# Four tiles of the residual stream in DRAM while a seventh expert's gate and up weights stand in their place

## The chip, the core and the metric

The kernel runs on one core of a Trainium2 chip. Its engines are TensorE (PE, with its weight loads listed as PEld), VectorE (DVE), ScalarE (ACT), GpSimd (POOL) and SyncE (SP, which issues most of the DMA transfers; POOL issues the gathers and scatters). Sixteen DMA engines move the data. The metric is the device time of one execution in microseconds (us); the time before is 1137.75 us, the median of three runs.

## The reference, cut to what matters

Two layers of a streaming encoder for 512 prompt rows and 64 sample rows of width 1024, 576 rows in all. Each layer has a mixer and then a mixture of experts; each adds to the residual stream x. The part that the change touches is the mixture:

```python
def hier_moe(h, w_rg, w_re, w_gate, w_up, w_down):      # h: rmsnorm of x
    ...                                                  # top expert group, then the top 2 of its 8 experts
    return routed_experts(xt, expert_id, gates, w_gate, w_up, w_down)

    def expert_block(args):                              # inside routed_experts: one expert e, its rows xb
        xb, e = args
        return (jax.nn.silu(xb @ w_gate[e]) * (xb @ w_up[e])) @ w_down[e]
...
        xp = xp + hier_moe(rmsnorm(xp, norm_ffn[layer]), ...)   # x is needed again only here
```

There are 32 experts in each layer, and each has 1 MB of gate, 1 MB of up and 1 MB of down weights in 32-bit floats. All 32 are loaded in each layer. The residual x is not read between the norm ahead of the experts and the sum behind them.

## The kernel before, in words

Rows stand in five tiles, four of 128 rows and one of 64, in the buffer `x` (`x[:, j, :]`, 4 KB per row). Layer 0 has an attention and pooling mixer, layer 1 a gated MLP. Ahead of the experts of a layer, each tile is normalized into `mid` and stored to `h_rows` in DRAM (`store_rows`, L373 to L376); routing then gives each expert 64 slots, and POOL gathers the rows of `h_rows` for two experts at a time. Such two experts are a *pair*: 16 pairs per layer (`PAIRS`), 128 slots each.

For pair i PE turns the gathered rows (L1301), multiplies them with the gate and up weights of both experts (`up`, L1602, 32 matmuls), turns the hidden rows and multiplies with the down weights (`down`, L1615, 16 matmuls). POOL scatters the result to `y_rows`. Behind all pairs, `combine` loads `y_rows` (L426) and DVE adds its rows, times their gates, to x (L1234, L1236). Rows beyond an expert's 64 slots go to overflow pairs that run after pair 15 (`npairs`; SP's loads for them are L411 and L414). In the profiled execution layer 1 has one of them and layer 0 none.

Weights stand in three places for pairs: `wgu[0]` and `wgu[1]` in `ring`, and `wgu[2]` in `dw`, the buffer of the dense weights. Each holds gate and up of two experts. Before PE starts on pair 0, SP has issued loads for pairs 0 and 1 and for one expert of pair 2; the other expert of pair 2 waits until the gathers of pairs 0 and 1 have landed (`s_xg`, L420). From then on a slot is refilled when PE is through with it, in SP's program order: `gu(i, b, used)` waits until `used` pairs have had their gate and up products (`s_gud`), `dn(i, b, used)` until `used` pairs have had their down products (`s_dd`).

- `gu(3, 0, 1)`: pair 3 into slot 0, once pair 0 is through; `gu(4, 1, 2)`: pair 4 into slot 1, once pair 1 is through
- in a loop, `gu(5, 0, 4)`, `gu(6, 1, 5)`, `gu(7, 0, 6)` and so on: pair 5 into slot 0 once pair 3 (the fourth) is through, then one pair for each that PE ends
- slot 2 (`dw`) serves pair 2 alone

SP issues in program order; a wait holds all that stands behind it. In layer 0, SP issues the dense weights 7 and 8 of the next mixer (`dense(7)`, `dense(8)`, 2 MB each into the halves of `dw`) right behind the last expert weights; ACT splits weights 8 into a high and a low part (`split(8)`) after the first gated-MLP product of the next layer.

Of the kernel before, what the change touches and what calls it, by code (L numbers as in the profile page):

```python
# [95 lines left out]
def build(nc, a, out):  # L96

    es = ExitStack()
    with es:
# [5 lines left out]

        h_rows = [dram(f"h_rows{l}", [T, D]) for l in range(2)]
        y_rows = [dram(f"y_rows{l}", [2 * T, D]) for l in range(2)]


        x = sb("x", [P, NT, D])  # L110
# [54 lines left out]
        wgu = [ring[:, 12288 * b:12288 * b + 8192].rearrange("p (e w c n) -> p e w c n", e=2, w=2, c=C) for b in range(2)]  # L165

        wgu.append(dw[:, :, :, :].rearrange("p e c n -> p (e c n)").rearrange("p (e w c n) -> p e w c n", e=2, w=2, c=C))
        wdn = [ring[:, 12288 * b + 8192:12288 * b + 12288].rearrange("p (e c n) -> p e c n", e=2, c=2) for b in range(2)]

        wdn.append(hT[:, :, :].rearrange("p c t -> p (c t)")[:, 0:4096].rearrange("p (e c n) -> p e c n", e=2, c=2))  # L170
# [117 lines left out]
        s_sg, s_hh, s_ht2 = sem("silu_done"), sem("hidden"), sem("hidden_turned")  # L288
        s_hte, s_dd, s_yea, s_yed = sem("hiddenT"), sem("down_done"), sem("y_by_act"), sem("y_by_dve")
        s_moe = [sem(f"moe_done{l}") for l in L2]  # L290
        s_cl = [sem(f"y_loaded{j}") for j in range(NT)]
        s_cry, o_cry, o_fr = ([sem(f"{n}{l}") for l in L2] for n in ("carried", "ov_carried", "ov_rows_out"))

# [38 lines left out]
        def _(sp):  # L332
# [29 lines left out]
            def gate_ups(l, e0, dst, signal, ks=(0, 1)):  # L362
                for k in ks:
                    for i, w in enumerate(("moe_w_gate", "moe_w_up")):
                        sp.dma_start(dst[:, k, i], a[w][l, bass.ds(e0 + k, 1)]  # L365
                                     .rearrange("e (p c) n -> p (e c) n", c=C)).then_inc(signal, 16)
# [6 lines left out]
            def store_rows(n, l, tiles=range(NT)):  # L373
                for j in tiles:
                    sp.wait_ge(s_h, NT * n + j + 1)
                    sp.dma_start(h_rows[l][T0[j]:T0[j] + ROWS[j], :], row(n, j)[0:ROWS[j], :]).then_inc(s_hst[j % 2], 16)  # L376

            def experts(l):

                def gu(i, b, used):  # L380
                    sp.wait_ge(s_gud, used + PAIRS * l)
                    gate_ups(l, 2 * i, wgu[b], s_wgu[l][b])

                def dn(i, b, used):
                    sp.wait_ge(s_dd, used + PAIRS * l)
                    downs(l, 2 * i, wdn[b], s_wd[l][b])

                gu(3, 0, 1)
                dn(3, 0, 1)
                gu(4, 1, 2)  # L390
                dn(4, 1, 2)
                with sp.Fori(2, PAIRS // 2 - 1) as r:
                    gu(2 * r + 1, 0, 2 * r)
                    dn(2 * r + 1, 0, 2 * r)
                    gu(2 * r + 2, 1, 2 * r + 1)
                    dn(2 * r + 2, 1, 2 * r + 1)
                gu(PAIRS - 1, 0, PAIRS - 2)
                dn(PAIRS - 1, 0, PAIRS - 2)
                if l == 0:
                    for q in (7, 8):  # L400
                        dense(q)

                sp.wait_ge(s_ovf, l + 1)
                npairs = sp.value_load(ovf[0:1, NOV + 1:NOV + 2], min_val=0, max_val=NOV // 2)
                with sp.If(npairs > 0):
                    with sp.Fori(0, npairs) as m:
                        sp.wait_ge(o_d[l], m + 1)
                        es_ = [sp.value_load(ovf[0:1, bass.ds(2 * m + k, 1)], min_val=0, max_val=NE - 1) for k in range(2)]
                        for k, e in enumerate(es_):
                            for i, w in enumerate(("moe_w_gate", "moe_w_up")):  # L410
                                sp.dma_start(wgu[1][:, k, i], a[w][l, bass.ds(e, 1)]  # L411
                                             .rearrange("e (p c) n -> p (e c) n", c=C)).then_inc(o_wgu[l], 16)
                        for k, e in enumerate(es_):
                            sp.dma_start(wdn[1][:, k], a["moe_w_down"][l, bass.ds(e, 1)]  # L414
                                         .rearrange("e (p c) n -> p (e c) n", c=2)).then_inc(o_wd[l], 16)
                with sp.Else():
                    pass

            def third_pair(l, k):
                sp.wait_ge(s_dwf, 6 * (l + 1) + 1 - k)  # L420
                gate_ups(l, 4, wgu[2], s_wgu[l][2], (k,))

            def combine(l):
                sp.wait_ge(s_moe[l], 1)
                for j in range(NT):
                    sp.dma_start(cb[0:ROWS[j], j], y_rows[l][2 * T0[j]:2 * (T0[j] + ROWS[j]), :]  # L426
                                 .rearrange("(p k) n -> p k n", k=2)).then_inc(s_cl[j], 16)

            sp.dma_start(x[:, 0, :], a["x_prompt"][0, 0:P, :]).then_inc(s_xl[0], 16)
            load_gain(0)  # L430
# [28 lines left out]
            for o, lo, w in ((2, OK_, 256), (3, OV, 256), (4, OKI, 64)):  # L459
# [1 line left out]
                sp.dma_start(dst.rearrange("(j p) n -> p j n", p=P), R[:, 0:4, lo:lo + w]).then_inc(s_kvo, 16)  # L461
                dst = out[o + 4][0, 0] if o == 4 else out[o + 4][0, 0].rearrange("t h d -> t (h d)")
                sp.dma_start(dst, R[0:TS, 4, lo:lo + w]).then_inc(s_kvo, 16)
            store_rows(1, 0, range(0, 3))
            sp.wait_ge(s_pv, NU)
            downs(0, 2, wdn[1], s_wd[0][1])
            store_rows(1, 0, range(3, 4))
            sp.wait_ge(s_ops, 2 * NT)
            sp.wait_ge(s_kvo, 16 * 6)
            downs(0, 0, wdn[0], s_wd[0][0])  # L470
# [4 lines left out]
            for b in range(2):  # L475
                sp.wait_ge(s_xg[0][b], 16)
            third_pair(0, 0)
            load_gain(2)
            experts(0)
            combine(0)  # L480
# [16 lines left out]
            downs(1, 4, wdn[2], s_wd[1][2])  # L497
            third_pair(1, 1)
            gate_ups(1, 0, wgu[0], s_wgu[1][0], (1,))
            store_rows(3, 1, range(0, 3))  # L500
            sp.wait_ge(s_dwf, 13)
            downs(1, 0, wdn[0], s_wd[1][0])
            store_rows(3, 1, range(3, NT))
# [2 lines left out]
                sp.wait_ge(s_xg[1][b], 16)  # L506
            third_pair(1, 0)
            downs(1, 2, wdn[1], s_wd[1][1])
            load_gain(4)
            experts(1)  # L510
            combine(1)
# [416 lines left out]
        def _(dve):  # L928
# [301 lines left out]

            def combine(l, j):
                r = ROWS[j]
                dve.wait_ge(s_cl[j], 16 * (l + 1))
                link(dve.scalar_tensor_tensor(x[0:r, j, :], cb[0:r, j, 0, :], gates[0:r, j, 0:1], x[0:r, j, :],  # L1234
                                              ALU.mult, ALU.add))
                dve.scalar_tensor_tensor(x[0:r, j, :], cb[0:r, j, 1, :], gates[0:r, j, 1:2], x[0:r, j, :],  # L1236
                                         ALU.mult, ALU.add).then_inc(s_res, 1)
# [61 lines left out]
        def _(pe):  # L1299
# [293 lines left out]
            def experts(l):  # L1593
# [5 lines left out]
                def up(b, w):  # L1599
                    for c in range(C):  # L1600
                        for k in range(2):
                            ins = pe.matmul(ps[2 + b][64 * k:64 * k + 64, :].rearrange("p (w n) -> p w n", w=2),  # L1602
                                            xT[:, b, c, 64 * k:64 * k + 64], w[:, k, :, c, :], start=(c == 0), stop=(c == C - 1))
                    return ins

                def turn_hidden():
# [15 lines left out]
                        pe.wait_ge(s_xte, i + PAIRS * l)  # L1622
                    turn_rows(b).then_inc(s_xt, 1)

                def pair(i, b, g, w, gw, first=False, last=False):
                    pe.wait_ge(s_wgu[l][w], 64 * gw)
                    pe.wait_ge(s_xte, i + 1 + PAIRS * l)
                    if not first:
                        pe.wait_ge(s_hh, i - 1 + PAIRS * l)
                    up(b, wgu[w]).then_inc(s_gud, 1)  # L1630
                    if not (last and b == 1):
                        turned(i + 1, 1 - b, g + b)
                    pe.wait_ge(s_hh, i + 1 + PAIRS * l)
                    if not (first and b == 0):
                        pe.wait_ge(s_hte, i + PAIRS * l)
                    turn_hidden().then_inc(s_ht2, 1)
                    pe.wait_ge(s_wd[l][w], 32 * gw)
                    pe.wait_ge(s_hte, i + 1 + PAIRS * l)
                    if not (first and b == 0):
                        pe.wait_ge(s_yea, i + PAIRS * l)  # L1640
                        pe.wait_ge(s_yed, i + PAIRS * l)
                    down(b, wdn[w]).then_inc(s_dd, 1)
# [2 lines left out]
                pair(0, 0, 1, 0, 1, first=True)  # L1645
                pair(1, 1, 1, 1, 1, first=True)
                pair(2, 0, 2, 2, 1)
                pair(3, 1, 2, 0, 2)
                with pe.Fori(2, PAIRS // 2 - 1) as r:
                    pair(2 * r, 0, r + 1, 1, r)  # L1650
                    pair(2 * r + 1, 1, r + 1, 0, r + 1)
# [6 lines left out]
                with pe.If(npairs > 0):  # L1658
                    with pe.Fori(0, npairs) as m:
                        pe.wait_ge(o_xg[l], 16 * m + 16)  # L1660
                        turn_rows(0).then_inc(o_t[l], 1)
                        pe.wait_ge(o_te[l], m + 1)
                        pe.wait_ge(o_wgu[l], 64 * m + 64)
                        up(0, wgu[1]).then_inc(o_gu[l], 1)
                        pe.wait_ge(o_h[l], m + 1)
                        turn_hidden().then_inc(o_ht[l], 1)
                        pe.wait_ge(o_hte[l], m + 1)
                        pe.wait_ge(o_wd[l], 32 * m + 32)
                        down(0, wdn[1]).then_inc(o_d[l], 1)
# [94 lines left out]
```

## Time and profile before

| | us |
|---|---|
| median of 3 runs | 1137.75 (1133.67 to 1138.25) |
| the profiled execution | 1137.98 |
| its span, first to last instruction | 1136.1 |
| PE busy | 925.9 (81%) |
| PE busy, `up` (L1602) / `down` (L1615) | 249.2 / 113.3 |
| DVE / ACT / POOL busy | 361.4 / 274.2 / 184.5 |
| chain of waits, share of PE / DMA | 58% / 23% |
| HBM read / written | 269.28 MB / 26.03 MB |

The page divides the span into 40 slices of 28.4 us; a digit is a busy share in tenths. The experts of layer 0 lie at about 343 to 592 us, those of layer 1 at about 836 to 1105 us. Landing times are counted from the issue on SP to the time when the whole transfer, all 16 DMA engines' shares of it, has landed.

### The profile page before, as it was taken

To read this page: it belongs to the slowest core of one execution; us is meant where nothing else is said; L and a number is where in the kernel's file an instruction comes from. 1 tells how busy PE (TensorE), PEld (TensorE's weight loads), DVE (VectorE), ACT (ScalarE), POOL (GpSimd) and SP (SyncE) were. 2 spreads that over 40 slices of the span, in tenths; PEclk is the share of its full clock that TensorE was granted. 3 is DMA by queue.
4 is the path that set the end of the run, shared out by engine and by line. 5 is a ranking of instruction groups with operands and counts; after the bars stand their busy time and mean duration, and the time that the engine had idled before them with its cause. 6 is when DMAs were issued, how large, how long until landed. Compare 5 with 4: busy or idle time off the path is not lost.

```text
span 1136.1 us, 12504 instructions
## 1 busy us (share of the span) xinstructions
PE 925.9 (81%) x4500; PEld 517.2 (46%) x4500; DVE 361.4 (32%) x902; ACT 274.2 (24%) x580; POOL 184.5 (16%) x260
## 2 busy tenths in 40 slices
PE   6999989999929997778756999999569987778750
PEld 4566545455524433233225789978424433233220
DVE  3048994343360110011029164423421110010017
ACT  4132234455402111011024432312211111011012
POOL 0000710000011221110102433330012211110110
PEclk9999998999958999899886999999669999999895
DMA  8210133400378999999976322045669999999926
GB/s 263 89 59 1 59 124 128 169 19 19 145 294 324 370 419 422 421 421 418 420 255 193 107 61 100 25 201 204 250 230 415 375 421 421 421 421 419 387 111 230
DMA packets 65784, 279.19 MB, mean 246 GB/s; under 512 B 14813, under 2 KB 21853, under 8 KB 39242
## 3 DMA queue, kind: packets, MB, share of 16 engines
q1 hardware_dynamic: 55946, 259.68, 58.1%
q0 software_dynamic: 9792, 18.90, 4.5%
q8 instruction: 29, 0.48, 0.2%
q14 instruction: 17, 0.14, 0.0%
HBM read 269.28 MB, written 26.03 MB: 260 GB/s over the span
## 4 chain that ended last, share of the span: by engine, by line
PE 58%; DMA 23%; DVE 7%; ACT 4%; POOL 4%; issue 3%; SPq 1%; POOLq 0%; ACTq 0%; DVEq 0%
DMA ring<-in_moe_w_up 20%; PE bank L1602 16%; PE bank L1336 12%; PE bank L1325 8%; PE bank L1301 5%; PE bank L1707 5%; PE bank L1615 4%; PE bank L1384 3%; PE bank L1448 1%; PE bank L1496 1%; POOL mid L548 1%; DVE mid L951 1%; SPq L365 1%; PE bank L1463 1%; PE bank L1722 1%
## 5 line engine op out<-in xcount | busy, mean ns | idle before, releaser
L1602 PE MATMUL bank<-ring,mid 128*64 128x512 f32 x992 | 249.2, 660 | 57.5 <-DMA ring<-in_moe_w_up 53.6
L1602 PEld LDWEIGHTS bank<-ring,mid 128*64 128x64 f32 x992 | 84.0, 151 | 219.6 <-issue 207.7
L652 ACT ACTIVATE mid<-bank 128x512 f32<-128x512 f32 (+6 forms) x182 | 84.7, 508 | 265.1 <-PE bank L1615 124.1
L1301 PE MATMUL bank<-con,mid 128*128 128x128 f32 (+2 forms) x614 | 97.3, 299 | 48.5 <-DVE mid L951 32.7
L1615 PE MATMUL bank<-ring,mid 128*64 128x512 f32 x496 | 113.3, 597 | 18.6 <-issue 12.9
L1301 PEld LDWEIGHTS bank<-con,mid 128*128 128x128 f32 (+2 forms) x614 | 80.2, 186 | 94.8 <-issue 49.2
L1203 DVE TENSOR_TENSOR mid<-mid,bank 128x256 f32<-128x256 f32 x32 | 13.5, 421 | 312.3 <-ACT mid L849 312.3
L1336 PE MATMUL bank<-dw,hT 128*128 128x402 f32 (+1 forms) x384 | 105.4, 458 | 0.6 <-PE bank L1336 0.6
L849 ACT ACTIVATE mid<-bank 128x256 f32<-128x256 f32 x32 | 12.3, 385 | 287.4 <-PE bank L1602 287.4
L1336 PEld LDWEIGHTS bank<-dw,hT 128*128 128x128 f32 (+1 forms) x384 | 57.6, 177 | 41.4 <-issue 7.2
L1615 PEld LDWEIGHTS bank<-ring,mid 128*64 128x64 f32 x496 | 39.0, 136 | 71.6 <-issue 71.6
L1336 PE MATMUL bank<-dw,ring 128*128 128x512 f32 (+1 forms) x192 | 69.5, 533 | 0.3 <-PE bank L1336 0.3
L564 POOL COPY six<-tab 128x2 int32 (+1 forms) x32 | 5.7, 178 | 374.7 <-DVE mid L1211 374.7
L1211 DVE COPY mid<-bank 128x512 f32<-128x512 f32 x32 | 22.1, 691 | 122.8 <-PE bank L1615 122.8
L585 POOL TENSOR_TENSOR dw_low<-dw,dw_high 128x2048 fp32r<-128x2048 f32 x10 | 47.9, 4813 | 72.8 <-ACT dw_high L652 72.8
L652 ACT ACTIVATE ring<-bank 128x128 f32<-128x128 f32 (+5 forms) x76 | 30.5, 425 | 100.0 <-PE bank L1336 61.7
L564 POOL COPY gix<-tab 128x2 int32 (+1 forms) x34 | 7.5, 220 | 266.7 <-DVE tab L1179 259.7
L677 ACT ACTIVATE mid<-x 128x1024 f32<-128x1024 f32 (+1 forms) x25 | 26.4, 1056 | 60.7 <-DVE x L1236 29.2
L571 POOL DMA_INDIRECT mid<-h_rows,gix x34 | 35.8, 1054 | 18.0 <-issue 18.0
L1336 PEld LDWEIGHTS bank<-dw,ring 128*128 128x128 f32 (+1 forms) x192 | 26.6, 172 | 25.4 <-issue 21.2
L578 POOL DMA_INDIRECT y_rows<-mid,six x32 | 32.2, 1007 | 17.4 <-issue 17.4
L1325 PE MATMUL bank<-dw_high,hT_high 128*128 128x512 f32 (+1 forms) x80 | 32.2, 403 | 2.1 <-POOL dw_low L585 1.7
(203 smaller groups left out, 1167.4 us busy)
## 6 DMA issues: line engine op xcount, KB each, us to landing
ring<-in_moe_w_gate SPq DMA_DIRECT2D x62, 1024.0 KB, 12.2
ring<-in_moe_w_up SPq DMA_DIRECT2D x62, 1024.0 KB, 15.6
ring<-in_moe_w_down SPq DMA_DIRECT2D x62, 1024.0 KB, 17.9
dw<-in_gm_w_in SPq DMA_DIRECT2D x4, 2048.0 KB, 19.8
ring<-y_rows SPq DMA_DIRECT2D x8, 1024.0 KB, 7.8
dw<-in_par_w_in SPq DMA_DIRECT2D x4, 1608.0 KB, 9.1
dw<-in_par_w_out SPq DMA_DIRECT2D x2, 2048.0 KB, 8.4
hT<-in_moe_w_down SPq DMA_DIRECT2D x4, 1024.0 KB, 13.5
```

The source lines that it names most:

```text
L571: pool.indirect_dma_start(xg[:, b, :], None, h_rows[l], bass.IndirectOffsetOnAxis(ap=gix[:, b, 0:1], axis=0), bounds_check=T - 1, oob_is_e ...
L578: pool.indirect_dma_start(y_rows[l], bass.IndirectOffsetOnAxis(ap=six[:, b, 1:2], axis=0), yb[:, b, :], None, bounds_check=2 * T - 1, oob_ ...
L585: pool.tensor_tensor(dwl[:, q % 2, 4 * k:4 * k + 4, :], part, high[q - 7][:, 4 * k:4 * k + 4, :].bitcast(F32), ALU.subtract).then_inc(s_lo, 1)
L652: return act.activation(dst, src, ACT.Copy, scale=scale)
L677: act.activation(junk[0:ROWS[j], :], x[0:ROWS[j], j, :], ACT.Square, scale=D ** -0.5, accum_out=st[0:ROWS[j], j:j + 1]).then_inc(s_ssq, 1)
L1301: return pe.transpose(dst, src, ident[0:k, 0:k])
L1325: ins = pe.matmul(acc, left[:, c, cols], right[:, c, :], start=(c == 0 and n == 0), stop=(c == C - 1 and n == 2))
L1336: ins = pe.matmul(acc, left(c), cols, start=(c == 0), stop=(c == C - 1))
L1384: ins = pe.matmul(unit_bank(n)[:, 0:HALF], dw[:, 0, c, g * P:(g + 1) * P], hT[:, c, (m % 2) * HALF:(m % 2 + 1) * HALF], start=(c == 0), st ...
L1602: ins = pe.matmul(ps[2 + b][64 * k:64 * k + 64, :].rearrange("p (w n) -> p w n", w=2), xT[:, b, c, 64 * k:64 * k + 64], w[:, k, :, c, :], ...
L1615: ins = pe.matmul(ps[6 + hf][64 * k:64 * k + 64, :], hhT[:, b, c, 64 * k:64 * k + 64], w[:, k, c, hf * 512:hf * 512 + 512], start=(c == 0) ...
L1707: ins = pe.matmul(ps[u_bank(n) + k][:, 0:HALF], w[:, c, cols], rows[:, c, k * HALF:(k + 1) * HALF], start=(c == 0 and i == 0), stop=(c == ...
```

## The change

Tiles 0 to 3 of x are stored to a DRAM buffer `x_rows` as soon as the mixer's sum for them is in place (`store_x`). When they are stored and normalized, the 16 KB per partition that they held take gate and up of expert 6, the first expert of pair 3 (`fourth_pair`, `wgx`). The load for pair 3 behind pair 0 then brings only expert 7 (`ks=(1,)`), and PE takes the gate and up of expert 6 from `wgx`. Behind the last expert weights SP loads the four tiles back (`load_x`); `combine` on DVE waits for them. In layer 0 the load of dense weights 8 moves from there to behind the loads of `y_rows`. The counts that PE waits for on slot 0 go down by the two transfers that are gone.

```diff
+        wgx = x[:, 0:4, :].rearrange("p j d -> p (j d)").rearrange("p (w c n) -> p w c n", w=2, c=C)
...
+            def store_x(l, tiles):
+                for j in tiles:
+                    sp.wait_ge(s_res, 21 + j if l else 2 * j + 2)
+                    sp.dma_start(x_rows[l][P * j:P * j + P, :], x[:, j, :]).then_inc(s_xst, 16)
+
+            def fourth_pair(l):
+                sp.wait_ge(s_xst, 64 * (l + 1))
+                sp.wait_ge(s_h, NT * (2 * l + 1) + 4)
+                for i, w in enumerate(("moe_w_gate", "moe_w_up")):
+                    sp.dma_start(wgx[:, i], a[w][l, 6].rearrange("(p c) n -> p c n", c=C)).then_inc(s_wgx[l], 16)
+
+            def load_x(l):
+                sp.wait_ge(s_gud, 4 + PAIRS * l)
+                for j in range(4):
+                    sp.dma_start(x[:, j, :], x_rows[l][P * j:P * j + P, :]).then_inc(s_xl[j], 16)
+
             def experts(l):
-                def gu(i, b, used):
+                def gu(i, b, used, ks=(0, 1)):
                     sp.wait_ge(s_gud, used + PAIRS * l)
-                    gate_ups(l, 2 * i, wgu[b], s_wgu[l][b])
+                    gate_ups(l, 2 * i, wgu[b], s_wgu[l][b], ks)
...
-                gu(3, 0, 1)
+                gu(3, 0, 1, (1,))
                 dn(3, 0, 1)
...
                 if l == 0:
-                    for q in (7, 8):
-                        dense(q)
+                    dense(7)
+                load_x(l)
...
             def combine(l):
...
+                if l == 0:
+                    dense(8)
...
-            store_rows(1, 0, range(0, 3))
+            for j in range(3):
+                store_rows(1, 0, (j,))
+                store_x(0, (j,))
             sp.wait_ge(s_pv, NU)
             downs(0, 2, wdn[1], s_wd[0][1])
             store_rows(1, 0, range(3, 4))
+            store_x(0, (3,))
...
             third_pair(0, 0)
+            fourth_pair(0)
             load_gain(2)
             experts(0)
...
-            store_rows(3, 1, range(0, 3))
+            for j in range(3):
+                store_x(1, (j,))
+                store_rows(3, 1, (j,))
+            store_x(1, (3,))
             sp.wait_ge(s_dwf, 13)
...
             downs(1, 2, wdn[1], s_wd[1][1])
+            fourth_pair(1)
             load_gain(4)
             experts(1)
...
             def combine(l, j):
                 r = ROWS[j]
+                if j < 4:
+                    dve.wait_ge(s_xl[j], 16 * (l + 2))
                 dve.wait_ge(s_cl[j], 16 * (l + 1))
...
-                def pair(i, b, g, w, gw, first=False, last=False):
-                    pe.wait_ge(s_wgu[l][w], 64 * gw)
+                def pair(i, b, g, w, gw, first=False, last=False, fourth=False):
+                    pe.wait_ge(s_wgu[l][w], 64 * gw - 32 if w == 0 and not first else 64 * gw)
+                    if fourth:
+                        pe.wait_ge(s_wgx[l], 32)
...
-                    up(b, wgu[w]).then_inc(s_gud, 1)
+                    up(b, [wgx if fourth else wgu[w][:, 0], wgu[w][:, 1]]).then_inc(s_gud, 1)
...
-                pair(3, 1, 2, 0, 2)
+                pair(3, 1, 2, 0, 2, fourth=True)
```

The order of SP's transfers at the head of the experts of layer 0, before (`dw` is slot 2, `ring` slots 0 and 1; `gate_up_done` is `s_gud`, `down_done` is `s_dd`):

```order
L365 DMA dw<-in_moe_w_gate 128x2048 [waits dense_used,gathered01,gathered00]
L365 DMA dw<-in_moe_w_up 128x2048
L354 DMA gain<-in_norm_mix 128x1024 [waits rows_normed]
L365 DMA ring<-in_moe_w_gate 128x2048 [waits gate_up_done]
L365 DMA ring<-in_moe_w_up 128x2048
L365 DMA ring<-in_moe_w_gate 128x2048
L365 DMA ring<-in_moe_w_up 128x2048
L370 DMA ring<-in_moe_w_down 128x2048 [waits down_done]
```

The same place after:

```order
L368 DMA dw<-in_moe_w_gate 128x2048 [waits dense_used,gathered01,gathered00]
L368 DMA dw<-in_moe_w_up 128x2048
L390 DMA x<-in_moe_w_gate 128x2048 [waits rows_normed,x_stored]
L390 DMA x<-in_moe_w_up 128x2048
L357 DMA gain<-in_norm_mix 128x1024 [waits rows_normed]
L368 DMA ring<-in_moe_w_gate 128x2048 [waits gate_up_done]
L368 DMA ring<-in_moe_w_up 128x2048
L373 DMA ring<-in_moe_w_down 128x2048 [waits down_done]
```

Two transfers of 1 MB each moved from behind the first wait for `gate_up_done` to ahead of it. Those of pair 4 and of the loop behind it stand as before.

SP at the end of the experts of layer 1, before, from the last down weights to the loads of the overflow pair (`ov_down1` comes when pair 14 is through):

```order
L370 DMA ring<-in_moe_w_down 128x2048
L404 TENSOR_LOAD ovf [waits overflow_table]
L404 ISA x2
L405 COMPARE_AND_BRANCH
L406 UNCONDITIONAL_BRANCH
L406 ISA
L408 ISA [waits ov_down1]
```

The same place after:

```order
L373 DMA ring<-in_moe_w_down 128x2048
L395 DMA x<-x_rows1 128x1024 [waits gate_up_done]
L395 DMA x<-x_rows1 128x1024 x3
L423 TENSOR_LOAD ovf [waits overflow_table]
L423 ISA x2
L424 COMPARE_AND_BRANCH
L425 UNCONDITIONAL_BRANCH
L425 ISA
L427 ISA [waits ov_down1]
```

Four transfers of 512 KB each now stand between the last weights of pair 15 and the weights of the overflow pair.

## Rows read from the trace of the kernel before

**Rows 1.** The page's second part: DMA busy tenths in 40 slices.
```profile
DMA  8210133400378999999976322045669999999926
```
**Rows 2.** Chain of waits, layer 0's experts: start us, us, what.
```profile
383.66 6.87 PE bank L1602 x32
...
417.42 22.76 DMA ring<-in_moe_w_up
...
440.40 8.59 PE bank L1602 x32
```
**Rows 3.** Waits of PE, 343 to 416 us: engine, line, waited for: us, times, longest.
```profile
PE bank L1615 <- issue: 2.4, 4, 0.7
PE bank L1602 <- ACT mid L652: 1.3, 1, 1.3
PE bank L1615 <- DVE mid L1207: 0.6, 1, 0.6
```
**Rows 4.** Windows, layer 0: stretch, its us, five engines' busy us, PEclk, DMA share, GB/s.
```profile
351.00:353.00 2.00, 2.00 (x12) 0.64 (x9) 0.00 (x0) 0.20 (x1) 0.00 (x0) 1.00 0.10 41
...
389.00:393.00 4.00, 3.44 (x21) 1.87 (x19) 0.85 (x2) 1.47 (x3) 0.00 (x0) 1.00 0.55 155
393.00:400.00 7.00, 7.00 (x36) 2.88 (x34) 0.69 (x1) 0.60 (x1) 1.75 (x5) 1.00 1.02 424
```
**Rows 5.** Timeline of SP's issues, layer 0: start us, us, line, operation, tiles, count.
```profile
352.79 0.33 SPq L365 DMA_DIRECT2D ring<-in_moe_w_gate  x1
...
390.75 0.35 SPq L365 DMA_DIRECT2D ring<-in_moe_w_gate  x1
```
**Rows 6.** Landing of the second transfer issued on L370 at 371.4 us: us from issue.
```profile
ring<-in_moe_w_down SPq DMA_DIRECT2D x1, 1024.0 KB, 17.9
```
**Rows 7.** Timeline of SP's issues, layer 1.
```profile
884.98 0.35 SPq L365 DMA_DIRECT2D ring<-in_moe_w_gate  x1
```
**Rows 8.** Landing of the second transfer issued on L370 at 865.5 us.
```profile
ring<-in_moe_w_down SPq DMA_DIRECT2D x1, 1024.0 KB, 20.3
```
**Rows 9.** Landing of the transfers issued at 884.98 and at 390.75 us.
```profile
ring<-in_moe_w_gate SPq DMA_DIRECT2D x1, 1024.0 KB, 6.7
ring<-in_moe_w_gate SPq DMA_DIRECT2D x1, 1024.0 KB, 5.1
```
**Rows 10.** Windows in other stretches: the last row store of layer 0, its experts' end, the next mixer.
```profile
308.00:310.00 2.00, 1.78 (x15) 1.14 (x10) 0.83 (x2) 0.04 (x1) 0.00 (x0) 1.00 0.27 37
576.00:580.00 4.00, 4.00 (x22) 1.33 (x20) 0.00 (x0) 0.00 (x0) 0.64 (x1) 1.00 1.00 267
...
614.00:624.00 10.00, 10.00 (x49) 8.39 (x49) 9.24 (x13) 4.63 (x10) 4.54 (x2) 0.99 0.00 0
```
**Rows 11.** Timeline of ACT: the split of dense weights 8.
```profile
635.23 3.71 ACT L652 ACTIVATE dw_high<-dw 128x2048 fp32r<-128x2048 f32 x2
```
**Rows 12.** Timeline of SP's issues, end of layer 1's experts.
```profile
1050.61 0.80 SPq L370 DMA_DIRECT2D ring<-in_moe_w_down  x2
...
1068.14 0.93 SPq L411 DMA_DIRECT2D ring<-in_moe_w_up  x1
```
**Rows 13.** Landing of the transfer issued on L411 at 1068.14 us.
```profile
ring<-in_moe_w_up SPq DMA_DIRECT2D x1, 1024.0 KB, 16.2
```
**Rows 14.** Chain of waits, end of layer 1's experts.
```profile
1068.86 10.10 PE bank L1602 x32
...
1084.59 1.11 PE bank L1301 x8
...
1086.94 7.11 PE bank L1602 x32
```
**Rows 15.** Windows, end of layer 1's experts.
```profile
1068.00:1074.00 6.00, 5.14 (x12) 1.48 (x14) 0.00 (x0) 0.00 (x0) 0.06 (x1) 0.51 0.94 380
...
1086.00:1088.00 2.00, 1.06 (x6) 0.50 (x8) 0.00 (x0) 0.81 (x2) 1.46 (x4) 1.00 0.09 37
```
**Rows 16.** The page's third part: queue of the gathers and scatters, packets, MB, share.
```profile
q0 software_dynamic: 9792, 18.90, 4.5%
```

More of the change, by code:

```diff
@@ L107, in build @@
         y_rows = [dram(f"y_rows{l}", [2 * T, D]) for l in range(2)]
+        x_rows = [dram(f"x_rows{l}", [TP, D]) for l in range(2)]
         x = sb("x", [P, NT, D])
@@ L290, in build @@
         s_moe = [sem(f"moe_done{l}") for l in L2]
+        s_xst, s_wgx = sem("x_stored"), [sem(f"gate_up_in_x_loaded{l}") for l in L2]
         s_cl = [sem(f"y_loaded{j}") for j in range(NT)]
@@ L1602, in up @@
                             ins = pe.matmul(ps[2 + b][64 * k:64 * k + 64, :].rearrange("p (w n) -> p w n", w=2),
-                                            xT[:, b, c, 64 * k:64 * k + 64], w[:, k, :, c, :], start=(c == 0), stop=(c == C - 1))
+                                            xT[:, b, c, 64 * k:64 * k + 64], w[k][:, :, c, :], start=(c == 0), stop=(c == C - 1))
                     return ins
@@ L1663, in experts @@
                         pe.wait_ge(o_wgu[l], 64 * m + 64)
-                        up(0, wgu[1]).then_inc(o_gu[l], 1)
+                        up(0, [wgu[1][:, k] for k in range(2)]).then_inc(o_gu[l], 1)
                         pe.wait_ge(o_h[l], m + 1)
```

## The prediction

> **What bounds the kernel now.** I read the page's DMA line first: the two stretches of nines are the experts of the two layers, where the sixteen DMA engines are full [rows 1]. The chain of waits comes next. In layer 0 it runs through PE alone up to the gate and up products of pair 5, and only then turns to weights: a transfer issued at 417.42 us is waited for until 440.40 [rows 2]. The list of PE's waits from 343 to 416 us agrees: three lines, none of them a DMA [rows 3]. So the stage has two parts. In the first, PE runs at its own pace on weights that are already there; in the second, weights set the pace.
>
> What matters is how the second part begins. SP asks for pair 5 only when pair 3 is through its gate and up products; that issue stands at 390.75 us [rows 5]. The transfer issued last before it, at 371.4, landed after 17.9 us, at 389.3 [rows 6]. When the release comes, SP's queue is empty, and the engines idle at a share of 0.55 from 389 to 393, gathers and scatters included; from 393 on they are full at 424 GB/s [rows 4]. The second part therefore starts with an event of PE, and its length is the bytes issued from then on. In layer 1 the release is at 884.98 [rows 7] and the last earlier transfer landed at 865.5 + 20.3 = 885.8 [rows 8]: the slowest DMA engine is 0.8 us late, the others are not.
>
> **Part 1: 2 MB moved ahead of the first release, in each layer.** Gate and up of expert 6 no longer follow pair 0 (issue at 352.79) but come right behind the last load of pair 2. There is a hole for them: the share is 0.10 from 351 to 353 [rows 4]. So all that follows lands up to about 3 us earlier, 371.4's transfer near 386 instead of 389.3. But nothing is issued earlier for that: pair 5 still waits for pair 3's products, in the order of SP it stands behind the same wait, and PE reaches it at its own pace, without a wait for weights to be taken away [rows 3]. The half of slot 0 that pair 3 no longer uses stays empty. The hole moves from 351 to the time ahead of 390.75; the bytes after 390.75 are the same. Layer 0: 0 us. Its bounds: nothing below 0, since the last landing leaves 1.4 us of room already; above, the new wait of PE for expert 6 would cost only if the 2 MB landed after 383.66, where pair 3 starts [rows 2], and they are issued some 40 us ahead.
>
> Layer 1: the slowest engine can gain. The first transfer after the release landed in 6.7 us there and in 5.1 in layer 0 [rows 9], so at most 1.6 us, at least 0. I take 0.5, since the lateness is 0.8 and the holes that the 2 MB can fill are shorter there. Term: -0.5 us.
>
> **Part 2: storing four tiles.** Eight stores of 0.52 MB, at 424 GB/s 1.2 us of the engines each. In layer 0 three of them fall in the mixer's slices, with DMA digits 0, 0 and 3 [rows 1]; the fourth follows the row store of tile 3, and from 308 to 310 the share is 0.27 [rows 10]. In layer 1 the digits are 5 and 6. The waits they add on SP (for the sum into x) are over before the waits for the normalized rows of the same or the next tile. Term 0; without that cover, 1.2 us for a store that a gather waits behind. The issues on SP, some 0.4 us each, fall where SP waits anyway.
>
> **Part 3: loading x back, and weights 8 later, in layer 0.** The four loads (2.10 MB) take the place of dense weights 8 (2.10 MB), ahead of the same `y_rows` loads: no change there, and DVE's new wait is for transfers that stand ahead of those it waits for already. Behind it on DVE stand the sums and norms of the next layer, so a late tile would cost its whole delay. Weights 8 now follow the `y_rows`. Before, everything queued there had landed by 614 us; dense weights move at 267 GB/s [rows 10], so 2.10 MB push that to 614 + 7.9 = 622. ACT splits them at 635.23 [rows 11]. Room: 13 us. Term 0; past that, each us late is a us on the chain.
>
> **Part 4: loading x back in layer 1.** Nothing stood there before. SP issues the four loads right behind the down weights of pair 15 (1050.61) and ahead of the weights of the overflow pair, whose last gate and up transfer goes out at 1068.14 [rows 12] and lands 16.2 us later, at 1084.3 [rows 13]. PE starts on it at 1086.94 [rows 14]: 2.6 us of room. The 2.10 MB cost the engines 4.9 us at 424 GB/s. The tiles' rows are 4 KB; the nearest row on such pieces is the queue of gathers and scatters, 18.90 MB in 4.5% of the span [rows 16], 370 GB/s with its small packets counted in, which gives 5.7 us. I take 5.2, nearer to the first, because of those packets. It counts in full only for an engine that has no idle time there, and one or two have none: the share is 0.09 from 1086 to 1088, 1.4 of 16 engines still at work when the rest are done [rows 15]. PE then waits 5.2 - 2.6 = 2.6 us. Its clock comes on top. Before, PE stopped 1.2 us (1085.70 to 1086.94) and the product took 7.11 us; behind longer waits for weights the same 32 matmuls took 8.59 us at 440.40 and 10.10 at 1068.86 [rows 2, 14], with the granted clock at 0.51, near the lower of its two levels [rows 15]. A stop of 3.8 us would add 1.5 to 3.0; I take 2.1. Term: +4.7, bounds 0 and 6.1. The down weights of that pair follow 2.10 MB later, 4.9 us, and are needed only behind the product of 7.11 us: hidden.
>
> The Trainium skill, "DMA: Bandwidth & Descriptors", section "Latency and other measured facts", says that DMA engines 7 and 15 are usually slower in traces than the others. The share of 0.09 agrees in number, though no view here names the engine. By that rule the lag is there again after the change and the term stands; if all engines were alike, the landing would come early enough and the term would be 0.
>
> **The sum.** 1137.98 (profiled execution, 1.9 of it outside the span) + 0 - 0.5 + 0 + 0 + 4.7 = 1142.2. The median of the runs shown is 0.2 below the profiled execution, so 1142.0 us.
>
> **Rivals.**
> 1. *The saving arrives.* 2.10 MB less at 424 GB/s in the full stretch, 4.9 us in each layer: 1137.8 - 9.9 = 1127.9, or 1132.6 with the term of part 4. For it: the stage is full of DMA by every average [rows 1]. Against: the empty queue at 390.75. It needs backlog at the release, and only layer 1 shows any, 0.8 us. The Trainium skill, the same page, section "Rules for kernel authors", advises to issue a DMA early and wait for it late; by that rule the change should gain these 9.9 us, and the trace's hole of 389 to 393 speaks against it.
> 2. *The loads of x in layer 1 are hidden.* The engines idle between pair 15's weights and the overflow's and take them in; only part 1 is left: 1137.8 - 0.5 = 1137.3. For it: the share of 0.94 while those transfers run [rows 15]. Against: what counts is the last engine.
> 3. *Slower by more.* The loads of x are not kept behind the weights of pair 15 but share the engines with them, and pair 15 itself starts late. That product stands on the chain at 1068.86 the moment its weights land [rows 14], without room, so it decides from the first us: up to 4.9 us there, and 4.7 as in part 4 if the overflow's weights move as much: 1147.4. Against: in layer 0 dense weights stand in the same place.
> 4. *The forecast:* the overflow pair waits, 1138 to 1144.
>
> **How the numbers follow.** Forecast 0.50 (within 0.5% in 0.35, slower in 0.15), rival 2 0.22 (same), rival 1 0.13 (faster in 0.11), rival 3 0.15 (slower). 0.5%, about what a measurement of this kernel can tell from no change, is 5.7 us: 1132.1 to 1143.4. So faster 0.11, same 0.59, slower 0.30. Range 1132 to 1147: it leaves out most of rival 1 and the upper end of rival 3, about 0.18. The likeliest case alone: 1138 to 1144.
>
> **What would show it.** Part 1: SP's issue for pair 5 within 1 us of 38.0 us after its issue for pair 3 (352.79 to 390.75 before [rows 5]), with a longer idle stretch ahead of it, and no hole behind the last load of pair 2. If that issue is followed by full engines without a gap, part 1 is wrong and rival 1 lives. Part 3: ACT's split at the same distance from the end of the first product, without a DMA wait ahead of it. Part 4: a wait of the overflow pair's first product for its up weights, some 2 to 4 us, and a lower granted clock behind it; if the product starts at ACT's copy as before, rival 2 is right, and if pair 15's wait grows, rival 3. An expert stage that is shorter by 3 us or more in either layer, or a second wait in the hand-over of layer 0, would make the prediction wrong.

## The result, and the profile after

The changed kernel takes 1142.35 us (median of 14 runs, 1140.19 to 1145.35), the kernel before 1137.91 us in 14 runs beside it: a ratio of 1.0047, 95% interval 1.0032 to 1.0061. The forecast was 1142.0 us. That is a loss of 4.4 us, 2 MB of early loads notwithstanding; the profile shows where the early loads went and where the loss stands.

The chain of waits of the changed kernel, layer 0's experts (start us, us, what; L1633 is the gate and up product, L1602 before), answers to [rows 2]:

```profile
384.17 6.87 PE bank L1633 x32
...
417.79 22.43 DMA ring<-in_moe_w_up
...
440.45 8.80 PE bank L1633 x32
```

And PE's waits from 343 to 416 us, to [rows 3]:

```profile
PE bank L1646 <- issue: 2.4, 4, 0.7
PE bank L1633 <- ACT mid L681: 1.3, 1, 1.3
PE bank L1646 <- DVE mid L1236: 0.6, 1, 0.6
```

It is the same picture as before, half a microsecond later. PE walks through the first part at its own pace without a wait for weights, and the first product that waits for a transfer stands at 440.45 instead of 440.40. The timeline of SP's issues has the loads that moved (L390) and the two issues named in the prediction:

```profile
343.40 0.38 SPq L390 DMA_DIRECT2D x<-in_moe_w_gate  x1
343.82 0.71 SPq L390 DMA_DIRECT2D x<-in_moe_w_up  x1
...
353.30 0.33 SPq L368 DMA_DIRECT2D ring<-in_moe_w_gate  x1
...
391.26 0.35 SPq L368 DMA_DIRECT2D ring<-in_moe_w_gate  x1
```

From the second L368 issue back to the first it is 37.96 us, to the hundredth what it was [rows 5]. The landings of the last transfer issued ahead of that release (issued at 371.95 us) and of the first behind it (391.26; KB, us from issue):

```profile
ring<-in_moe_w_down SPq DMA_DIRECT2D x1, 1024.0 KB, 15.1
```

```profile
ring<-in_moe_w_gate SPq DMA_DIRECT2D x1, 1024.0 KB, 4.9
```

The transfers of one slot add to one semaphore, and the view takes their landings from its count in the order of issue. So only the last of them has the landing of a whole transfer, as the 15.1 here and those of [rows 6], [rows 8] and [rows 13]; the 4.9 and those of [rows 9] are bounds from below.

The queue is empty at 387.0 instead of 389.3 [rows 6]: it waits 4.2 us for PE where it waited 1.4. The windows say the same in bytes (stretch, its us, busy us of PE, PEld, DVE, ACT and POOL, granted clock, DMA share, GB/s). After:

```profile
351.00:353.00 2.00, 2.00 (x12) 0.55 (x8) 0.00 (x0) 0.00 (x0) 0.00 (x0) 1.00 1.01 422
...
384.00:400.00 16.00, 15.44 (x78) 6.71 (x76) 2.23 (x4) 2.66 (x5) 4.43 (x11) 1.00 0.67 252
343.00:400.00 57.00, 53.59 (x250) 23.04 (x252) 6.14 (x12) 10.41 (x19) 11.31 (x26) 0.95 0.90 358
```

Before:

```profile
384.00:400.00 16.00, 15.44 (x78) 6.72 (x76) 2.03 (x4) 2.45 (x5) 4.54 (x11) 1.00 0.84 330
343.00:400.00 57.00, 54.05 (x252) 23.26 (x254) 6.14 (x12) 9.96 (x18) 11.17 (x24) 0.96 0.91 362
```

The hole at 351 is gone (share 1.01, it was 0.10 [rows 4]), and the one ahead of the release has grown (252 GB/s, it was 330). Over the whole stretch of 57 us both kernels move the same: 57 x 362 = 20.6 MB before, 57 x 358 = 20.4 MB after. The early megabytes were paid back before 400 us.

The loss stands at the end of layer 1. The chain there answers to [rows 14]:

```profile
1068.65 19.54 DMA ring<-in_moe_w_up
1088.20 0.04 issue
1088.24 9.22 PE bank L1633 x32
```

The timeline of PE, with the idle time ahead of each product and what ended it, after:

```profile
1067.75 8.78 PE L1633 MATMUL bank<-ring,mid 128*64 128x512 f32 x32 [2.15 <-DMA ring<-in_moe_w_up]
...
1088.24 9.20 PE L1633 MATMUL bank<-ring,mid 128*64 128x512 f32 x32 [4.95 <-DMA ring<-in_moe_w_up]
```

And pair 15 before:

```profile
1068.86 10.07 PE L1602 MATMUL bank<-ring,mid 128*64 128x512 f32 x32 [3.77 <-DMA ring<-in_moe_w_up]
```

The overflow pair's product (1088.24) now follows a DMA and no longer a copy on ACT. Its last weights landed 19.5 us after their issue where it was 16.2 [rows 13], and it took 9.22 us where it was 7.11 [rows 14]. From pair 15's product to this one it is 1088.24 - 1067.75 = 20.49 us, before 1086.94 - 1068.86 = 18.08: 2.41 us, and 9.22 - 7.11 = 2.11 us of the product itself, 4.5 us together. The window behind the stop shows a granted clock of 0.50, the lower level:

```profile
1086.00:1092.00 6.00, 3.76 (x10) 1.23 (x12) 0.00 (x0) 0.00 (x0) 1.06 (x1) 0.50 0.33 133
```

### The profile page after: what moved, and what is told of

Same layout as the page of the kernel before. It is cut to its first block, busy times and chain, and to the rows that moved or that the text cites. A ratio compares the mean times of both kernels' runs of the same rounds, so it can differ in the third digit from the quotient of the medians.

```text
span 1139.4 us, 12530 instructions
## 1 busy us (share of the span) xinstructions
PE 926.5 (81%) x4500; PEld 516.9 (45%) x4500; DVE 361.3 (32%) x902; ACT 274.2 (24%) x580; POOL 184.5 (16%) x260
## 4 chain that ended last, share of the span: by engine, by line
PE 57%; DMA 24%; DVE 6%; ACT 4%; POOL 4%; issue 3%; SPq 1%; POOLq 0%; ACTq 0%; PEldq 0%; DVEq 0%
DMA ring<-in_moe_w_up 22%; PE bank L1633 15%; PE bank L1367 12%; PE bank L1356 8%; PE bank L1332 5%; PE bank L1740 5%; PE bank L1646 4%; PE bank L1415 3%; PE bank L1479 1%; PE bank L1527 1%; POOL mid L577 1%; SPq L368 1%; PE bank L1494 1%; PE bank L1755 1%; DVE mid L980 1%
## 5 line engine op out<-in xcount | busy, mean ns | idle before, releaser
L1633 PE MATMUL bank<-ring,mid 128*64 128x512 f32 x960 | 249.4, 663 | 59.9 <-DMA ring<-in_moe_w_up 57.3
L1633 PEld LDWEIGHTS bank<-ring,mid 128*64 128x64 f32 x960 | 82.6, 152 | 214.3 <-issue 195.7
L593 POOL COPY six<-tab 128x2 int32 (+1 forms) x32 | 5.7, 178 | 371.4 <-DVE mid L1240 371.4
```

## The experiments

Edits are against the changed kernel where nothing else is said, and each time is a median beside runs of the kernel before on the same chip (1137.58 us for the loads ahead in layer 0 only and for the last two kernels, 1137.73 for the other four). The intervals of the ratios are 1.5 to 3 us wide to either side, so smaller differences of medians show nothing by themselves.

**The four loads behind the overflow pair's weights, in both layers** (here as in all diffs, the context is SP's list).

```diff
                 if l == 0:
                     dense(7)
-                load_x(l)
...
                 with sp.Else():
                     pass
+                load_x(l)
```

> In both layers the four loads of the parked tiles are issued behind the overflow pair's weights instead of ahead of them. Theory of the prediction: all of the loss is the queue in layer 1, where these loads hold up the overflow pair's up weights; with them behind, the last of these weights land about 16 us after their issue, as in the kernel before, the overflow pair starts about as long after pair 15 as there (18.1 us between their first up products, 20.5 in the changed kernel) at the higher clock, and 4 to 5 us come off: 1137.5 to 1138.5 us, ratio to before 1.000. Rival (the loss lies in the traffic of 2 MB more to and from DRAM in each layer, wherever it stands): still 1141 to 1143, ratio 1.003 to 1.005.

Measured: 1138.22 us, ratio 1.0001 (0.9985 to 1.0017). The loss is gone. PE's timeline, pair 15 and the overflow pair:

```profile
1070.25 8.78 PE L1633 MATMUL bank<-ring,mid 128*64 128x512 f32 x32 [2.06 <-DMA ring<-in_moe_w_up]
1087.05 7.09 PE L1633 MATMUL bank<-ring,mid 128*64 128x512 f32 x32 [1.26 <-ACT mid L681]
```

The second product waits for ACT's copy again and takes 7.09 us, as before [rows 14]. Stores, loads and early weights are all still in this kernel; so the traffic as such costs nothing that can be measured, and its place in the queue costs it all.

**The loads ahead in layer 0 only.**

```diff
                 if l == 0:
                     dense(7)
-                load_x(l)
+                    load_x(l)
...
                 with sp.Else():
                     pass
+                if l == 1:
+                    load_x(l)
```

> The four loads stand ahead of the overflow pair's weights in layer 0, as in the changed kernel, and behind them in layer 1. Theory: in layer 0 they cost nothing there (they stand where the second part of dense(8) stood before), all of the loss is in layer 1, so this is the time of the run with the loads behind in both layers: ratio to before 0.999 to 1.001, 1137 to 1139 us. Rival (half of the loss is in each layer): ratio 1.002 to 1.003, 1140 us.

Measured: 1136.84 us, ratio 0.9999 (0.9985 to 1.0012). The loss is layer 1's alone, as far as the interval can tell.

**Two tiles ahead in layer 1, two behind.**

```diff
-            def load_x(l):
+            def load_x(l, tiles):
...
-                for j in range(4):
+                for j in tiles:
...
-                load_x(l)
+                load_x(l, range(4 if l == 0 else 2))
...
+                if l == 1:
+                    load_x(l, range(2, 4))
```

> In layer 1 two of the four parked tiles are loaded ahead of the overflow pair's weights and two behind them. Theory of the room: in the kernel before, the up weights of the overflow pair land 2.6 us before PE is done with pair 15; two tiles (1 MB, 2.6 us of queue at the prediction's price) use this up and no more, so the overflow pair waits 0 to 0.5 us and the clock stays up: 1137.5 to 1138.5 us. Rival (each byte ahead costs its share of the loss): half of the 4.5 us, 1140.

Measured: 1139.43 us, ratio 1.0012 (0.9992 to 1.0031): between the two, and the interval holds both. The timeline of PE tells more than the time:

```profile
1069.02 8.78 PE L1635 MATMUL bank<-ring,mid 128*64 128x512 f32 x32 [3.78 <-DMA ring<-in_moe_w_up]
1087.06 8.60 PE L1635 MATMUL bank<-ring,mid 128*64 128x512 f32 x32 [2.50 <-DMA ring<-in_moe_w_up]
```

The overflow pair does wait for its weights, 2.50 us, of which the 1.26 us for ACT's copy would stand anyway. So my theory was too generous: the room was not 2.6 us. The landing of the last up transfer in three kernels, first with none, then with two and with four tiles ahead of it (ahead of the first two stands SP's issue; that of the third is in the chain above):

```profile
1071.24 0.93 SPq L429 DMA_DIRECT2D ring<-in_moe_w_up  x1
```

```profile
ring<-in_moe_w_up SPq DMA_DIRECT2D x1, 1024.0 KB, 14.5
```

```profile
1068.29 0.88 SPq L430 DMA_DIRECT2D ring<-in_moe_w_up  x1
```

```profile
ring<-in_moe_w_up SPq DMA_DIRECT2D x1, 1024.0 KB, 18.7
```

```profile
ring<-in_moe_w_up SPq DMA_DIRECT2D x1, 1024.0 KB, 19.5
```

Counted from the start of pair 15's product, these are 15.5 us (issued at 1071.24, product at 1070.25), 18.0 (1068.29, 1069.02) and 20.4 (1068.65, 1067.75): each 1.05 MB costs 2.5 us, 420 GB/s. PE is ready 16.8 us after that start (1087.05 - 1070.25), so the room is 1.3 us. In the profile of before it was 2.6 only because pair 15's product itself took 10.10 us at the lower clock [rows 14], 8.8 here.

**Parked, but the room left empty.**

```diff
+                sp.wait_ge(s_xst, 64 * (l + 1))
...
-                gu(3, 0, 1, (1,))
+                gu(3, 0, 1)
...
-            fourth_pair(0)
...
-            fourth_pair(1)
...
-                    pe.wait_ge(s_wgu[l][w], 64 * gw - 32 if w == 0 and not first else 64 * gw)
+                    pe.wait_ge(s_wgu[l][w], 64 * gw)
...
-                pair(3, 1, 2, 0, 2, fourth=True)
+                pair(3, 1, 2, 0, 2)
```

> The four tiles are stored and loaded as in the changed kernel and their room stays unused: pair 3's first expert is loaded into slot 0 with the second one, as before. Theory: the early 2 MB saved nothing, so without it the time is that of the changed kernel, 1141.5 to 1143, ratio to before 1.003 to 1.006. Rival (the early load saves up to 4.9 us in each layer, and another cost hides that): 1147 to 1152, ratio 1.008 to 1.013.

Measured: 1143.22 us, ratio 1.0040 (1.0022 to 1.0058), the changed kernel's 1.0047 inside the interval. The early 2 MB save nothing that can be measured. Its PE timeline at the end of layer 1:

```profile
1069.31 9.97 PE L1632 MATMUL bank<-ring,mid 128*64 128x512 f32 x32 [3.89 <-DMA ring<-in_moe_w_up]
1089.86 9.93 PE L1632 MATMUL bank<-ring,mid 128*64 128x512 f32 x32 [3.82 <-DMA ring<-in_moe_w_up]
```

With the four tiles ahead, the overflow pair stands 20.55 us behind pair 15 here and 20.49 in the changed kernel, though pair 15's product takes 9.97 us here and 8.78 there: the landing sets that distance, not PE.

**The empty half of slot 0 filled at once.** Since pair 3's first expert stands in the parked tiles' room, half of slot 0 is free from pair 0's products on. Here SP loads pair 5's first expert into it behind pair 4's weights, with a semaphore of its own (`s_wge`), ahead of the release that pair 3 gives; and the four loads stand behind the overflow pair's weights.

```diff
-                with sp.Fori(2, PAIRS // 2 - 1) as r:
+                gate_ups(l, 10, wgu[0], s_wge[l], (0,))
+                gu(5, 0, 4, (1,))
+                dn(5, 0, 4)
+                gu(6, 1, 5)
+                dn(6, 1, 5)
+                with sp.Fori(3, PAIRS // 2 - 1) as r:
...
-                load_x(l)
...
+                load_x(l)
...
+                    if w == 0 and not first and not fourth:
+                        pe.wait_ge(s_wge[l], 32)
```

> As the run with the loads behind the overflow pair's weights, and besides, the half of slot 0 that the changed kernel leaves empty from pair 0's end on is filled at once with the first expert of pair 5, behind the down weights of pair 4, so that only 2 MB instead of 4 MB wait for the release that pair 3 gives. Theory: the changed kernel brings nothing since what it loads early only shifts into time in which the queue is empty later (from 387 to 393 us in layer 0); as this hole is filled, the queue is ahead by 2 MB, 4.9 us in each layer at the 424 GB/s of the bound stretch, so 1137.9 - 9.8 = 1128 us, 1127 to 1131, ratio 0.990 to 0.994. Rival 1 (the bytes ahead are lost again at a later release of a slot): within 1 us of the run with the loads behind, 1137 to 1138.5. Rival 2 (only one layer gives it): 1133.

Measured: 1131.09 us (6 runs), ratio 0.9932 (0.9907 to 0.9957): faster than both kernels, 7.1 us below the run with the loads behind, though not by the 9.8 of the theory. Its windows in layer 0 and layer 1:

```profile
343.00:400.00 57.00, 54.23 (x252) 23.44 (x254) 6.15 (x12) 9.76 (x18) 11.16 (x24) 0.96 0.99 396
...
872.00:896.00 24.00, 22.90 (x112) 10.06 (x108) 2.98 (x6) 4.05 (x8) 5.59 (x12) 1.00 1.01 401
```

And those of the run with the loads behind:

```profile
343.00:400.00 57.00, 54.36 (x252) 23.32 (x254) 6.15 (x12) 9.64 (x18) 11.32 (x25) 0.96 0.91 364
...
872.00:896.00 24.00, 22.78 (x112) 10.11 (x110) 3.08 (x6) 4.13 (x8) 4.99 (x12) 1.00 0.93 377
```

In layer 0, 57 x (396 - 364) = 1.8 MB more are moved by 400 us, 4.3 us of the full stretch at 421 GB/s: most of what was brought forward. In layer 1 it is 24 x (401 - 377) = 0.6 MB, 1.4 us: the hole was smaller, as the slowest transfer was still under way at the release [rows 8]. Together 5.7 us; the 7.1 measured is known to no better than 2 us.

**The same in layer 0 only** (against the run with the early refill).

```diff
-                gate_ups(l, 10, wgu[0], s_wge[l], (0,))
-                gu(5, 0, 4, (1,))
+                if l == 0:
+                    gate_ups(l, 10, wgu[0], s_wge[l], (0,))
+                    gu(5, 0, 4, (1,))
+                else:
+                    gu(5, 0, 4)
...
-                    if w == 0 and not first and not fourth:
+                    if w == 0 and not first and not fourth and l == 0:
...
```

> As the run with slot 0 filled early, in layer 0 alone; layer 1 loads pair 5's first expert behind the release, with the second. Theory, from the profiles of that run: the gain is the empty time of the DMA engines around the release, which fell by about 4.7 us in layer 0 (shares of 384 to 400 us: 0.28, 0.46, 0.93 and 1.02 of the changed kernel, 1.02, 0.90, 0.95 and 1.00 there) and by under 2 us in layer 1 (0.76 and 0.83 from 880 to 888 us, 1.01 and 1.03 there): two thirds of the gain stays, 1133 to 1134 us, ratio 0.995 to 0.997. Rival (each layer gives half, as the same 2 MB are brought forward in each): 1134.5 to 1135, ratio 0.997 to 0.998.

Measured: 1133.24 us, ratio 0.9960 (0.9946 to 0.9974), as the theory had it, though the interval holds the rival's lower end too. It is 3.6 us below the loads ahead in layer 0 only, measured beside the same runs of before, and 5.0 below the run with the loads behind; the second layer adds 2.1, which the intervals alone do not tell from nothing. The profiles show the stages themselves. Layer 0 from its first gather to the load of `y_rows`, with the early refill and in the changed kernel:

```profile
335.65 4.37 DMA mid<-h_rows,gix
...
588.97 4.81 DMA ring<-y_rows
```

```profile
336.09 4.58 DMA mid<-h_rows,gix
...
592.78 4.73 DMA ring<-y_rows
```

These are 253.3 us and 256.7. All three kernels with the refill in layer 0 have 253.3 or 253.4, all six without it 256.3 to 259.3: 3 us or somewhat more. Layer 1 from its first gather to pair 15's product takes 235.9 and 236.4 us in the two kernels with the refill there, 237.8 to 238.2 in the five that have only the early load: about 2 us. So each layer gains, and layer 0 more.

**The early refill, with the loads ahead of the overflow pair again** (against the run with the early refill).

```diff
                     dense(7)
+                load_x(l)
...
                     pass
-                load_x(l)
```

> As the run with slot 0 filled early in both layers, with the four loads of the parked tiles ahead of the overflow pair's weights again. Theory: PE waits for weights at every pair up to the end in both kernels, so the queue in front of the overflow pair is the same, and the loads cost the same as in the changed kernel: 4 to 5 us above the run with the loads behind, 1135 to 1136 us, ratio 0.997 to 0.9985. Rival (the 2 MB ahead give room for the loads): 1131 to 1132, ratio 0.993 to 0.995.

Measured: 1136.41 us, ratio 0.9996 (0.9982 to 1.0009): 5.3 us above the run with the early refill, and 0.4 above the range of the theory. Being 2 MB ahead at the start gives no room at the end, since PE has used it up by then and waits for weights at pair 15 too:

```profile
1062.14 7.09 PE L1639 MATMUL bank<-ring,mid 128*64 128x512 f32 x32 [0.72 <-DMA ring<-in_moe_w_up]
1083.30 9.90 PE L1639 MATMUL bank<-ring,mid 128*64 128x512 f32 x32 [7.31 <-DMA ring<-in_moe_w_up]
```

The overflow pair waits 7.31 us and runs at the lower clock for most of its product:

```profile
1083.00:1089.00 6.00, 5.70 (x14) 1.72 (x16) 0.00 (x0) 0.00 (x0) 0.00 (x0) 0.50 0.19 77
```

This kernel does all that was meant, and nearly all of its gain is gone in one misplaced set of loads.

## Why the prediction was right, point by point

**Part 1, layer 0: right.** Predicted 0; the release came 37.96 us after pair 3's issue as before, the idle stretch ahead of it grew, and the bytes moved by 400 us stayed the same. The run with the room left empty agrees, and the early refill shows the other half: the same 2 MB are worth 3.6 to 5.0 us by the medians when they are taken from behind the release, not from ahead of it. The Trainium skill, "DMA: Bandwidth & Descriptors", section "Rules for kernel authors", advises, for overlapping DMA with compute, to issue a DMA early and wait on it late; the reason that it gives is that the fixed setup cost overlaps, so the 9.9 us of rival 1 are the prediction's reading and not the page's. The runs agree with the advice for the refill (7.1 us below the run with the loads behind); for the load of expert 6 they show no gain (1143.22 without it, 1142.35 with it): it had been early enough already.

**Part 1, layer 1: not borne out, and too small to matter.** Predicted -0.5, from transfers that land sooner behind the release. SP's issue at the release in the changed kernel, and its landing:

```profile
883.76 0.34 SPq L368 DMA_DIRECT2D ring<-in_moe_w_gate  x1
```

```profile
ring<-in_moe_w_gate SPq DMA_DIRECT2D x1, 1024.0 KB, 5.4
```

The landing takes 5.4 us where it took 6.7 [rows 9], but what follows is no shorter: from the release to pair 15's product it is 1068.86 - 884.98 = 183.9 us before [rows 7, 14] and 1067.75 - 883.76 = 184.0 after (184.1 with the room left empty). What is shorter lies ahead of the release. The first gather and the first gate and up product of the layer, after and before:

```profile
829.64 4.19 DMA mid<-h_rows,gix
...
837.17 8.44 PE bank L1633 x32
```

```profile
829.28 4.14 DMA mid<-h_rows,gix
...
836.76 10.06 PE bank L1602 x32
```

From the first gather to pair 15's product, 1068.86 - 829.28 = 239.6 us became 1067.75 - 829.64 = 238.1; that one product, 10.06 and 8.44, accounts for the 1.5 us. The early load does not make it faster by itself: with the early refill, which has that load too, it takes 10.07 us. Why it is faster in some executions stays open.

**Part 2, the stores: right within the measurement.** No run takes them away alone, but the run with the loads behind has all of them, at 1.0001.

**Part 3, layer 0's hand-over: right.** ACT's split of weights 8 and the load of these weights (issued at 595.34):

```profile
635.58 3.71 ACT L681 ACTIVATE dw_high<-dw 128x2048 fp32r<-128x2048 f32 x2
```

```profile
dw<-in_gm_w_in SPq DMA_DIRECT2D x1, 2048.0 KB, 18.3
```

They land at 613.6, 22 us ahead of the split and 8 us earlier than predicted: what had landed by 614 us before included transfers that SP now issues behind weights 8; layer 1's first gather stands 0.36 us later than before (829.64). The run with the loads ahead in layer 0 only agrees (0.9999).

**Part 4: right in sum, with its room mis-sized.** Predicted: 5.2 us of transfers, less 2.6 of room, plus 2.1 of clock, +4.7. Measured: +4.5 in the profile, and 4.1, 5.3 and 5.5 us in the medians of three pairs of kernels with and without the loads ahead in layer 1 (1142.35 against 1138.22 and 1136.84, 1136.41 against 1131.09). The transfers cost 4.9 us (20.4 - 15.5), nearer to the bound from the full stretch than to my 5.2. That one slow DMA engine decides the wait, as the prediction had it, fits the trace: the semaphore of the overflow pair's gate and up weights stands at 63 of its 64 steps at 1085.9 us and gets the last at 1088.2 (1082.2 and 1084.3 before). The room of 2.6 us was not a property of the kernel but of that execution: where pair 15's product takes 8.8 us, it is 1.3. So the +4.5 of the two profiles is partly luck: it sets a pair 15 of 10.1 us before against one of 8.8 after, 1.3 us that have nothing to do with the loads. Like against like it is more. With pair 15 at 8.8 us in both (the changed kernel and the run with the loads behind), the wait is 20.49 - 16.80 = 3.7 us and the product 9.20 - 7.09 = 2.1 us longer, 5.8; with pair 15 at 10 us in both (the room left empty and before), 20.55 - 18.08 = 2.5 and 9.93 - 7.09 = 2.8, 5.3. All lie inside the bounds of 0 to 6.1.

**The rivals.** Rival 1 (the saving arrives) fell with SP's issue at 391.26; that most of its 4.9 us for layer 0 can be had once the queue is fed shows in the refill (3.6 to 5.0 by the medians, over 3 in the profiles). Rival 2 (the loads are hidden) fell with the wait of 4.95 us. Rival 3 (pair 15 itself late) fell: the wait ahead of it was 2.15 us, 3.77 before.

## What to carry to other kernels

Ahead of moving a transfer to an earlier time, ask whether the queue is empty at the next release: if it is, only a transfer that stands behind that release is worth moving, and a buffer half that the move leaves free is where to put it. A load that nobody needs soon belongs behind the last load that somebody waits for, even when the engines look idle around it. And a room of one or two microseconds read from one execution is not safe where the clock can move by as much.

## What the runs showed of the hardware

A product behind a wait can take longer than the wait explains. The same 32 matmuls took 7.1 us behind an idle time of 1.25 us, 8.6 behind 2.50 (two tiles ahead), 9.2 behind 4.95 and 9.9 behind 7.31; in the last two the granted clock stood at 0.50 for the first part of the product (the windows from 1086 and from 1083 us above). The idle time just ahead does not set it alone: behind 3.77 us pair 15 took 10.07 (before) and behind 3.78 it took 8.78 (two tiles ahead), and 8.78 behind 2.06 or 2.15 as well.

The last step of a transfer can decide a wait. In the changed kernel the overflow pair's last up transfer (issued at 1068.65) landed 19.5 us later, at 1088.2, and the last of the 64 steps of its semaphore came 2.3 us behind the one before it. The first of the down transfers, issued behind it at 1069.42 and counted on another semaphore, has

```profile
ring<-in_moe_w_down SPq DMA_DIRECT2D x1, 1024.0 KB, 16.1
```

which is 1085.5, ahead of the up transfer: two down transfers share that semaphore, and shares of the second can fill its count. A landing time read for any but the last transfer on a semaphore is therefore no sign of how late its last share is. Which DMA engine lags, no view here names.
